# The own-token products of a two-layer decoder trunk in plain fp32, with the raw weights stationary

## The chip, the cores and the metric

The kernel runs on all 8 cores of one Trainium2 chip, each core on its own 64 of the 512 tokens, with no exchange between cores. The metric is the device time of the slowest core in microseconds. All arithmetic is fp32; where a fast product is wanted, an operand is split into a high and a low part of type fp32r, and three products (high-high, low-high, high-low) are added.

## What is computed

```python
for layer in range(2):
    h = h + 0.5 * swiglu(rms_norm(h, g_ffn1[layer]), w_ffn1_in[layer], w_ffn1_out[layer])
    u = rms_norm(h, g_mix[layer])
    if layer == 0: h = h + attn_mixer(u, w_attn_in, b_forget, w_attn_out)
    else:          h = h + pool_mixer(u, w_pool, pool_scale)
    h = h + 0.5 * swiglu(rms_norm(h, g_ffn2[layer]), w_ffn2_in[layer], w_ffn2_out[layer])
return rms_norm(h, g_final)[:, 16:]
```

Model width 1024, hidden width 2816, 16 meta tokens ahead of 512 tokens (528 in all). `attn_mixer` has 8 stick-breaking heads (a reverse cumulative sum of log-sigmoids instead of a softmax) and 8 forgetting heads (softmax with a decay), head size 64. `pool_mixer` takes trailing means over 2, 4, 8 and 16 tokens minus the token, in four groups of 256 channels, with a 256x256 map each.

## The kernel before

The weights are a stream of 300 units of 128x1024 fp32 (0.5 MB), fetched by SyncE in a fixed order (`fetch`) into numbered places: 13 of `raw`, from the end of the values 8 of `more_raw` (the space of x_hi and x_lo), and 9 of `kv_raw` (the space of keys and values), one after another as `pv_done` counts the pairs of heads that are through. `SLOT` gives each unit its place ahead of time, `LAST` the unit that had it before.

A unit of `SPLIT` is split into w_hi (ScalarE, L814) and w_lo (VectorE, L1054) in a ring of 4; its raw place is free after that. The stages, each a part of every engine's program, in this order:

- **First network** (units 0 to 67) over all 528 tokens in three blocks: `in_step` (L404) and the output product (L459), weights 128x128 stationary, 264 token columns moving, six products for each 128x128 block.
- **Keys** (68 to 75), likewise; between them the sums of squares (L394), the forget gates (L479) and the turning of the own 80 tokens of h to rows (L487).
- **Queries** (76 to 83), own 80 tokens only: 80 token columns stationary, 512 weight columns moving (L498), three fp32r products each.
- **Values** (84 to 91) over all tokens (L404), with the attention of pair m beside value product m: scores (`pair_scores`, L549, L555), masks, `stick_abs`, `stick_exp`, `stick_ln`, `sticks`, `fox_exp`, `fox_probs`, turning of the values (L523) and of the probabilities (L565), `weigh_values` (L579).
- **Projection** (92 to 99), `project`, L603: three units split, five plain fp32.
- **Two networks** `ffn(0)`, `ffn(1)` on 80 own tokens: `chunk_in` (L654) and `chunk_out` (L678), tokens stationary, 512 weight columns moving, hidden rows turned by `turn_hidden` (L664).
- **Pool** (2 units, plain): band product (L711), map (L722), and the move of the stream into two halves (L704, L734).
- **Last network** on 64 tokens, `last_in` (L759) and `last_out` (L780), plain fp32 from raw places, two products side by side in 64 stationary columns each. Then the last norm and the store.

The order in an engine is written out by hand; a wait on the semaphore of another engine's step holds back all that stands behind it.

Of the kernel before, what the change touches and what calls it, by code (L numbers as in the profile page):

```python
# [24 lines left out]
CORES = 8  # L25
# [12 lines left out]
CHUNK = 2 * P  # L38
NCH = FF // CHUNK
# [10 lines left out]
RAW = 13  # L50
MORE = 8
KV = 9
RING = 4
# [11 lines left out]
FFN_UNITS = 6 * NCH  # L65
# [4 lines left out]
LAST_TILES = (2, 2, 2, 2, 2, 1)  # L70
LAST_IN, LAST_OUT = [], []
_at = FFN_AT[2]
for _c, _n in enumerate(LAST_TILES):
    LAST_IN.append(_at)
    _at += DK * _n // 2
    if _c > 0:
        LAST_OUT.append(_at)
        _at += 2 * LAST_TILES[_c - 1]
LAST_OUT.append(_at)
K_ORDER = [4 * h + b for b in range(4) for h in range(2)]  # L80
O_SPLIT = 3
SPLIT = [u for u in range(POOL_AT) if not O_AT + O_SPLIT <= u < O_AT + DK]
# [8 lines left out]
COLS_A = D // 2  # L91
PART = COLS_A // 2
FIRST_UNITS = (0, 2, 5)
BEHIND = 2
G_FFN1, G_MIX, G_FFN2, G_FFN1B, G_MIXB, G_FFN2B = range(6)


BAND = KTILE
BANDS = len(WINDOWS) * BAND
C_IDENT, C_ONES, C_MASK, C_BAND, C_SEL = 0, P, 2 * P, 2 * P + 2 * Q, 2 * P + 2 * Q + BANDS  # L100
# [3 lines left out]
def in_unit(u0, j, i):  # L104

    return u0 + i if j == 0 else u0 + 4 + 6 * (j - 1) + i


def out_unit(u0, j, t):
    return u0 + 4 + 6 * j + 4 + t if j < NCH - 1 else u0 + FFN_UNITS - 2 + t  # L110


# [6 lines left out]
def split_when(pair):  # L119
    return V_AT + pair + 2 + RING if pair < DK - 2 else O_AT + 3 * (pair - DK + 2) + 2 + RING  # L120

# [3 lines left out]
_free += [(V_AT + DK - 1 + RING, RAW + s) for s in range(MORE)]  # L125
_free += [(split_when(KV_LAST[j]), RAW + MORE + j) for j in range(KV)]
for _u in range(UNITS):
    _at, _s = min(_free)
    _free.remove((_at, _s))
    _free.append((_u + 1, _s))  # L130
# [10 lines left out]
def trunk(nc, xT, weights, w_fg, b_fg, pad, gains_d, pool_scale, g_final, consts_d, out):  # L141
    ctx = ExitStack()
    with ctx:
# [8 lines left out]
        w_hi = sb("w_hi", [P, RING, UNIT], F32R)  # L152
        w_lo = sb("w_lo", [P, RING, UNIT], F32R)
        rinv = sb("rinv", [P, T])
        consts = sb("consts", [P, C_COLS])
        gains = sb("gains", [P, 6, DK])
# [8 lines left out]
        cols = sb("cols", [Q, 5])  # L165
        h_tok = sb("h_tok", [Q, D])
        o_hi = sb("o_hi", [P, O_SPLIT, Q], F32R)
        o_lo = sb("o_lo", [P, O_SPLIT, Q], F32R)
        o_all = sb("o_all", [P, DK, Q])

# [5 lines left out]
        final_row = sb("final_row", [P, COLS_A])  # L176
        scale_row = sb("scale_row", [P, COLS_A])
        sb("sums_rest", [P, 3 * T - 2 * COLS_A])

# [4 lines left out]
        e_buf = sb("e_buf", [Q, T], F32, mixing)  # L184
        cum = sb("cum", [Q, T], F32, mixing)
        probs = [sb(f"probs{i}", [Q, T], F32, mixing) for i in range(2)]
        sb("mixing_gap", [P, T], F32, mixing)
# [3 lines left out]
        q_tok = turned[0:Q, 0:D]  # L191

        last = ExitStack()
        x_last = sb("x_last", [P, 4, 2 * OWN], F32, last)
        x_pool = sb("x_pool", [P, 2, 4, OWN], F32, last)
        ph_last = sb("ph_last", [P, 2, 2, 2 * OWN], F32, last)
        last.close()
        px_hi = sb("px_hi", [P, DK, Q], F32R)
        px_lo = sb("px_lo", [P, DK, Q], F32R)
        xg = sb("xg", [P, DK, Q])  # L200
        sil = sb("sil", [P, 2, CHUNK])
        hid = sb("hid", [P, 2, CHUNK])
        ph_hi = sb("ph_hi", [P, 2, 2, Q], F32R)
        ph_lo = sb("ph_lo", [P, 2, 2, Q], F32R)
        band_s = sb("band_s", [Q, BANDS])
        fold = sb("fold", [P, OWN])
        norm = sb("norm", [P, 4])
        sb("mixing_rest", [P, 5 * T + 4 * NKT * Q - (3 * DK * Q + 4 * CHUNK + 8 * Q + BANDS + OWN + 4)])

# [16 lines left out]
        sb("kv_rest", [P, DK * PAIR - KV * UNIT])  # L226

        scratch = sb("scratch", [P, D])
        h_last = sb("h_last", [P, COLS_A])
        sb("attn_rest", [P, 3 * T + DK * Q - D - COLS_A])  # L230

# [8 lines left out]
        band = consts[0:Q, C_BAND:C_BAND + BANDS]  # L240
# [4 lines left out]
        landed = [sem(f"landed{i}") for i in range(RAW + MORE + KV)]  # L245
# [6 lines left out]
        rows_landed = sem("rows_landed")  # L252
# [11 lines left out]
        h_turned, h_tok_ready = sem("h_turned"), sem("h_tok_ready")  # L264
        q_out, q_turned, q_ready = sem("q_out"), sem("q_turned"), sem("q_ready")
# [11 lines left out]
        o_hi_ready, o_ready = sem("o_hi_ready"), sem("o_ready")  # L277
        out_done = sem("out_done")
        h_half = sem("h_half")
        x_turned, x_gained = sem("x_turned"), sem("x_gained")  # L280
        px_high, px_ready = sem("px_high"), sem("px_ready")
        squared, col_root, col_ready = sem("squared"), sem("col_root"), sem("col_ready")
        gu_silu, gu_hid = sem("gu_silu"), sem("gu_hid")
        fold_ready, moved = sem("fold_ready"), sem("moved")
        pool_x_ready, h_last_ready = sem("pool_x_ready"), sem("h_last_ready")
        last_turned, x_last_ready = sem("last_turned"), sem("x_last_ready")
        last_squared, last_summed = sem("last_squared"), sem("last_summed")
        last_root, last_rinv = sem("last_root"), sem("last_rinv")
        last_silu, last_hid = sem("last_silu"), sem("last_hid")
        last_ph_turned, last_ph = sem("last_ph_turned"), sem("last_ph")  # L290
        ph_turned, ph_high, ph_ready = sem("ph_turned"), sem("ph_high"), sem("ph_ready")
        band_ready, pooled = sem("band_ready"), sem("pooled")
# [5 lines left out]
        def raw_of(u):  # L298
            at = SLOT[u]
            if at < RAW:  # L300
                return raw[:, at, :]
            return more_raw[:, at - RAW, :] if at < RAW + MORE else kv_raw[:, at - RAW - MORE, :]
# [28 lines left out]
        def value_pair(i):  # L331
            return psum[2 if i == 1 else 0][:, :, 0:HALF]
# [12 lines left out]
        FFNS = [(FFN_AT[0], G_FFN2, Q, 2), (FFN_AT[1], G_FFN1B, Q, 4)]  # L345
        POOL_IN = 6
        JOINED = slice(400, 401)

        @block.sync
        def _(sp):  # L350
            def fetch(u):

                if LAST[u] is not None:
                    sp.wait_ge(*((lo_ready, RANK[LAST[u]] + 1) if LAST[u] in RANK else (unit_done, LAST[u] + 1)))
                elif RAW <= SLOT[u] < RAW + MORE:
                    sp.wait_ge(unit_done, V_AT + DK)
                elif SLOT[u] >= RAW + MORE:
                    sp.wait_ge(pv_done, KV_LAST[SLOT[u] - RAW - MORE] + 1)
                n = unit_cols(u)
# [10 lines left out]
            for e in range(2):  # L370
                sp.wait_ge(y_ready, e + 1)
                sp.dma_start(out[:, e * PART:(e + 1) * PART], scratch[0:OWN, e * PART:(e + 1) * PART]).then_inc(y_stored, 16)
            sp.wait_ge(y_stored, 64)

        @block.gpsimd
        def _(pool):
# [6 lines left out]
            pool.wait_ge(out_done, 2)  # L383
# [1097 lines left out]
```

## Time and profile before

| | us |
|---|---|
| median of 3 runs (lowest to highest) | 870.89 (869.45 to 871.53) |
| the profiled execution | 861.02 |
| its span, slowest core (all cores) | 859.2 (854.9 to 859.2) |
| TensorE busy | 816.3 (95%) |
| TensorE weight loads busy | 672.5 (78%) |
| VectorE, ScalarE busy | 470.4 (55%), 360.0 (42%) |
| moved by DMA | 160.90 MB, mean 187 GB/s |

Busy time is the union of the engine's instructions. A record of a matmul is longer than its turn on the engine, because matmuls overlap; the distance from one start to the next is what a stream of them costs. A plain fp32 product appears as two loads and two matmuls, an fp32r product or a transpose as one of each.

### The profile page before, as it was taken

The page shows a single profiled execution, that of the slowest core. Times are in us where ns is not written, and L with a number is a line of the kernel's source. Part 1 is how long each engine was busy: PE and PEld are TensorE (multiplying, and loading weights), DVE is VectorE, ACT ScalarE, POOL GpSimd, SP SyncE. Part 2 cuts the span into 40 slices and gives each one's busy share as a digit, 9 for nine tenths or more (in the row PEclk, how much of TensorE's full clock was granted, in tenths as well). Part 3 has the DMA queues.
Part 4 walks back from the last instruction along what each step waited for, and adds up shares of the span by engine and source line. Part 5 has one row for each costly group of instructions (what it writes and reads, how often), then busy time and mean ns, then how long its engine had stood idle before and what let it go on. Part 6 is the DMA issues. An engine that isn't in the chain of part 4 may idle for free.

```text
span 859.2 us, 13386 instructions; the slowest of 8 cores (854.9 to 859.2 us)
## 1 busy us (share of the span) xinstructions
PE 816.3 (95%) x5669; PEld 672.5 (78%) x5669; DVE 470.4 (55%) x571; ACT 360.0 (42%) x495; POOL 4.1 (0%) x12
## 2 busy tenths in 40 slices
PE   5999999999999999999999999999999999999765
PEld 4999999999999999999998888756665666642111
DVE  4754442344443344466536666759998999930001
ACT  5532221222221122244325444568888988821001
POOL 0000000000000000000000000000000000000000
PEclk9999999999999999999999999999999999999998
DMA  8943233233233213234136233699999999999995
GB/s 262 331 135 89 84 98 99 74 98 96 77 99 92 73 58 98 80 119 121 52 98 197 74 99 103 184 335 330 333 334 327 322 330 337 328 340 322 342 323 194
DMA packets 45306, 160.90 MB, mean 187 GB/s; under 512 B 5288, under 2 KB 5544, under 8 KB 45248
## 3 DMA queue, kind: packets, MB, share of 16 engines
q1 hardware_dynamic: 44800, 159.35, 58.0%
q8 instruction: 45, 0.74, 0.4%
q0 software_dynamic: 288, 0.57, 0.3%
q14 instruction: 13, 0.11, 0.0%
q10 hardware_dynamic: 160, 0.13, 0.0%
HBM read 159.77 MB, written 0.26 MB: 186 GB/s over the span
## 4 chain that ended last, share of the span: by engine, by line
PE 85%; DMA 10%; DVE 3%; ACT 1%; issue 1%; SPq 0%; DVEq 0%
PE pair L404 41%; PE pair L459 15%; PE pair L654 14%; PE pair L678 7%; DMA kv_raw<-weights 4%; DMA raw<-weights 3%; DMA more_raw<-weights 2%; PE pair L603 2%; PE pair L498 1%; PE pair L549 1%; PE pair L759 1%; PE pair L579 1%; PE pair L479 1%; PE pair L555 1%; DVE stats L1204 1%
## 5 line engine op out<-in xcount | busy, mean ns | idle before, releaser
L1054 DVE TENSOR_TENSOR w_lo<-raw,w_hi 128x1024 fp32r<-128x1024 f32 (+1 forms) x154 | 185.8, 1210 | 64.7 <-ACT w_hi L814 61.9
L404 PE MATMUL pair<-x_hi,w_hi 128*128 128x264 f32 x960 | 199.9, 289 | 14.7 <-DVE w_lo L1054 10.2
L814 ACT ACTIVATE w_hi<-raw 128x1024 fp32r<-128x1024 f32 (+1 forms) x154 | 160.5, 1043 | 105.4 <-PE pair L459 72.4
L404 PE MATMUL pair<-x_lo,w_hi 128*128 128x264 f32 x960 | 196.8, 287 | 0.0
L404 PE MATMUL pair<-x_hi,w_lo 128*128 128x264 f32 x960 | 195.8, 285 | 0.0
L404 PEld LDWEIGHTS pair<-x_hi,w_hi 128*128 128x128 f32 x960 | 150.3, 191 | 17.2 <-DVE w_lo L1054 11.6
L404 PEld LDWEIGHTS pair<-x_lo,w_hi 128*128 128x128 f32 x960 | 151.0, 190 | 0.0
L404 PEld LDWEIGHTS pair<-x_hi,w_lo 128*128 128x128 f32 x960 | 151.0, 191 | 0.0
L459 PE MATMUL pair<-hid_hi,w_hi 128*128 128x264 f32 x352 | 71.7, 285 | 0.0
L459 PE MATMUL pair<-hid_lo,w_hi 128*128 128x264 f32 x352 | 71.5, 285 | 0.0
L459 PE MATMUL pair<-hid_hi,w_lo 128*128 128x264 f32 x352 | 71.1, 283 | 0.0
L858 ACT ACTIVATE hid_hi<-hid_s 128x528 fp32r<-128x528 f32 x22 | 14.2, 646 | 103.7 <-DVE hid_s L1112 103.7
L654 PE MATMUL pair<-w_hi,px_hi 128*80 128x512 f32 x176 | 55.8, 398 | 1.7 <-DVE w_lo L1054 0.6
L459 PEld LDWEIGHTS pair<-hid_hi,w_lo 128*128 128x128 f32 x352 | 54.7, 189 | 0.0
L654 PE MATMUL pair<-w_lo,px_hi 128*80 128x512 f32 x176 | 54.7, 392 | 0.0
L459 PEld LDWEIGHTS pair<-hid_lo,w_hi 128*128 128x128 f32 x352 | 54.6, 188 | 0.0
L654 PE MATMUL pair<-w_hi,px_lo 128*80 128x512 f32 x176 | 54.4, 390 | 0.0
L459 PEld LDWEIGHTS pair<-hid_hi,w_hi 128*128 128x128 f32 x352 | 54.4, 189 | 0.0
L1054 DVE TENSOR_TENSOR w_lo<-kv_raw,w_hi 128x1024 fp32r<-128x1024 f32 x41 | 49.8, 1223 | 7.1 <-ACT w_hi L814 5.8
L1120 DVE SCALAR_TENSOR_TENSOR h<-pair,h 128x528 f32<-128x528 f32 x24 | 17.0, 708 | 53.9 <-PE pair L459 53.5
L855 ACT ACTIVATE silu_s<-gate_s 128x528 f32<-128x528 f32 x22 | 14.2, 647 | 75.3 <-DVE gate_s L1103 75.3
L814 ACT ACTIVATE w_hi<-kv_raw 128x1024 fp32r<-128x1024 f32 x41 | 43.3, 1057 | 2.2 <-PE pair L678 2.1
(176 smaller groups left out, 850.1 us busy)
## 6 DMA issues: line engine op xcount, KB each, us to landing
raw<-weights SPq DMA_DIRECT2D x178, 512.0 KB, 11.1
kv_raw<-weights SPq DMA_DIRECT2D x59, 512.0 KB, 18.8
more_raw<-weights SPq DMA_DIRECT2D x55, 512.0 KB, 18.5
raw<-weights SPq DMA_DIRECT2D x8, 384.0 KB, 3.5
h<-xT SPq DMA_DIRECT2D x8, 264.0 KB, 9.5
consts<-constants SPq DMA_DIRECT2D x1, 752.0 KB, 11.2
scale_row<-pool_scale POOLq DMA_DIRECT2D x2, 128.0 KB, 7.1
final_row<-g_final POOLq DMA_DIRECT2D x2, 128.0 KB, 8.7
```

What stands on the lines that cost most here:

```text
L404: mm = nc.tensor.matmul(psum[at][:, e, 0:HALF], w[:, blk], a[:, k, e * HALF:(e + 1) * HALF], start=(k == 0 and w is whi and a is x_hi), st ...
L459: mm = nc.tensor.matmul(psum[u % 4][:, e, 0:HALF], w[:, blk], a[:, l, e * HALF:(e + 1) * HALF], start=(l == 0 and w is whi and a is hid_hi ...
L479: mm = nc.tensor.matmul(psum[3][0:NH, e, 0:HALF], w[:, at], a[:, k, e * HALF:(e + 1) * HALF], start=(k == 0 and w is wf_hi and a is x_hi), ...
L498: mm = nc.tensor.matmul(psum[2][0:Q, e, :], a[:, k, 0:Q], w[:, e * 512:(e + 1) * 512], start=(k == 0 and a is x_hi and w is whi), stop=(k ...
L603: mm = nc.tensor.matmul(psum[0][0:Q, e, :], a, w[:, at], start=m == i == 0, stop=m == DK - 1)
L654: mm = nc.tensor.matmul(psum[1][0:n, c % 2, :], a[:, k, 0:n], w[:, at], start=(k == 0 and a is px_hi and w is whi), stop=(k == DK - 1 and ...
L678: mm = nc.tensor.matmul(psum[0][0:n, e, :], a[:, c % 2, t, 0:n], w[:, at], start=(begin and a is ph_hi and w is whi), stop=(end and w is wlo))
L814: nc.scalar.activation(w_hi[:, i % RING, 0:n], raw_of(v)[:, 0:n], ACT.Copy).then_inc(hi_ready, 1)
L855: nc.scalar.activation(silu_s[:, :], gate_s[:, :], ACT.Silu).then_inc(silu_ready, 1)
L858: nc.scalar.activation(hid_hi[:, l, :], hid_s[:, :], ACT.Copy).then_inc(hid_hi_ready, 1)
L1054: nc.vector.tensor_tensor(w_lo[:, i % RING, 0:n], raw_of(v)[:, 0:n], w_hi[:, i % RING, 0:n], ALU.subtract).then_inc(lo_ready, 1)
L1120: nc.vector.scalar_tensor_tensor(two(h[:, m, :]), pair(u % 4), 0.5, two(h[:, m, :]), ALU.mult, ALU.add)\
```

## The change

- Every unit from the queries on, but for the values, is used raw: 128x128 of it stationary in plain fp32, the own tokens (80, in the last network 64) moving. Products come out with channels on partitions, so the turnings of h, of the queries and of the hidden rows, and the moves of the stream, are gone. Eight column blocks accumulate in one PSUM tile, which VectorE clears first (`q_clear`, `out_clear`).
- The networks work by hidden tiles of 128 (`hidden_in`, `hidden_out`): 22 in each of three equal nets. The norm's sums come from products with ones (`own_sums`).
- Only the first network, keys and values are split, with a ring of 3.
- The places: 16 raw, 8, 11, 6 in the ring's space after the values, 1 in the space of the sums: 42.
- The 8 value products follow one another; pairs 0 to 3 have their scores within values 4 to 7, pairs 4 to 7 come between the projection's units.
- The pool is four window sums on VectorE; rows of scale and gain come with the gains, not by DMAs of GpSimd.

```diff
-RAW = 13
+RAW = 16
 MORE = 8
-KV = 9
-RING = 4
+KV = 11
+RING = 3
...
+VALUE_IN = (0, 2, 0, 2, 0, 2, 0, 0)
+VALUE_TURNED = (0, 2, 0, 2, 0, 2, 0, 0)
+WEIGHED_AFTER = (V_AT + 6, V_AT + 7, O_AT, O_AT + 2, O_AT + 3, O_AT + 4, O_AT + 5, O_AT + 6)
+SPLIT = [u for u in range(O_AT) if not Q_AT <= u < V_AT]
...
+def let_go(u):
+
+    return (SPLIT[RANK[u] - RING] if RANK[u] >= RING else -1) + 1 if u in RANK else u + 1
...
-_free += [(V_AT + DK - 1 + RING, RAW + s) for s in range(MORE)]
-_free += [(split_when(KV_LAST[j]), RAW + MORE + j) for j in range(KV)]
+_free += [(V_AT + DK, RAW + s) for s in range(MORE)]
+_free += [(WEIGHED_AFTER[KV_LAST[j]] + 1.5, RAW + MORE + j) for j in range(KV)]
+_free += [(V_AT + DK, RING_AT + s) for s in range(2 * RING)]
+_free += [(K_AT + 6.5, SUMS_AT)]
 for _u in range(UNITS):
...
                 if LAST[u] is not None:
                     sp.wait_ge(*((lo_ready, RANK[LAST[u]] + 1) if LAST[u] in RANK else (unit_done, LAST[u] + 1)))
-                elif RAW <= SLOT[u] < RAW + MORE:
+                elif RAW <= SLOT[u] < RAW + MORE or RING_AT <= SLOT[u] < SUMS_AT:
                     sp.wait_ge(unit_done, V_AT + DK)
...
+            pe.wait_ge(q_clear, 1)
+            pe.wait_ge(x_mix_ready, 1)
...
+                    mm = nc.tensor.matmul(own_columns(2, m, Q), w[:, m * P:(m + 1) * P], x_mix[:, k, :],
+                                          start=False, stop=k == DK - 1, skip_group_check=True)
                 mm.then_inc(unit_done, 1)
 
...
             def project(m):
 
...
-                        mm.then_inc(out_done, 1)
+                    pe.wait_ge(out_clear, 1)
+                for d in range(DK):
+                    mm = nc.tensor.matmul(own_columns(0, d, Q), w[:, d * P:(d + 1) * P], o_all[:, m, :],
+                                          start=False, stop=m == DK - 1, skip_group_check=True)
                 mm.then_inc(unit_done, 1)
 
-            for i in range(DK):
-                values(i)
-                pair_scores(i)
-                turn_values(i)
-                if i >= 1:
-                    turn_probs(i - 1, 1)
-                    turn_probs(i - 1, 0)
+            values(0)
+            values(1, (2, turn_values, 0))
+            values(2, (2, turn_values, 1))
+            values(3, (2, turn_values, 2))
+            values(4, (2, turn_values, 3), (5, pair_scores, 0))
+            values(5, (2, turn_values, 4), (5, pair_scores, 1))
+            values(6, (2, turn_values, 5), (5, turn_probs, 0), (6, pair_scores, 2))
+            turn_probs(1)
+            turn_values(6)
+            weigh_values(0)
+            values(7, (5, pair_scores, 3))
+            turn_probs(2)
+            turn_values(7)
+            weigh_values(1)
             project(0)
+            pair_scores(4)
+            turn_probs(3)
+            weigh_values(2)
             project(1)
             project(2)
-            weigh_values(DK - 2)
+            pair_scores(5)
+            turn_probs(4)
+            weigh_values(3)
             project(3)
+            pair_scores(6)
+            turn_probs(5)
+            weigh_values(4)
             project(4)
...
+            def hidden_in(s, l):
+
...
+                for part in range(2):
+                    w = landed_raw(gate_unit(u0, l) + part)
+                    at = part * Q
+                    for k in range(DK):
+                        if l == part == 0 and k % 4 == 0:
+                            pe.wait_ge(x_own_ready, 2 * s + k // 4 + 1)
+                        mm = nc.tensor.matmul(psum[1][:, l % 2, at:at + n], w[:, k * P:(k + 1) * P], x_own[:, k, 0:n],
+                                              start=k == 0, stop=k == DK - 1, skip_group_check=True)
+                    mm.then_inc(unit_done, 1)
...
+            def hidden_out(s, l):
+
...
+                    pe.wait_ge(out_clear, s + 2)
+                for d in range(DK):
+                    mm = nc.tensor.matmul(own_columns(0, d, n), w[:, d * P:(d + 1) * P], hid[:, l % 2, 0:n],
+                                          start=False, stop=l == FT - 1, skip_group_check=True)
                 mm.then_inc(unit_done, 1)
...
+            def masks(m):
                 mask(m, 0)
                 mask(m, 1)
                 fox_max(m)
-                values_out(m)
-                sticks(m)
+
+            queries()
+            for i in range(4):
+                before_result_of(V_AT + i)
+                values(i)
+                before_result_of(V_AT + i + 1)
+                values_out(i)
+            for m in range(4):
+                masks(m)
+                values(m + 4)
+                stick_sum(m)
+                values_out(m + 4)
+                stick_scan(m)
                 fox_probs(m)
...
+            clear(0).then_inc(out_clear, 1)
+            for m in range(4, DK):
+                masks(m)
+                stick_sum(m)
+                stick_scan(m)
+                fox_probs(m)
...
+            def net(s, norm):
+                u0, n = NETS[s]
...
+                    nc.vector.tensor_tensor(gu_s[:, l % 2, :, 0:n],
+                                            psum[1][:, l % 2, 0:2 * Q].rearrange("p (a q) -> p a q", a=2)[:, :, 0:n],
+                                            each_token(rinv_own, n, 2), ALU.mult).then_inc(scaled_ready, 1)
+                    dve.wait_ge(gu_silu, c + 1)
+                    if l >= 2:
+                        dve.wait_ge(unit_done, out_unit(u0, l - 2) + 1)
+                    nc.vector.tensor_tensor(hid[:, l % 2, 0:n], gu_s[:, l % 2, 1, 0:n], sil[:, l % 2, 0:n],
+                                            ALU.mult).then_inc(hid_own, 1)
...
```

## Rows read from the trace of the kernel before

**Rows 1.** The page's part 2: 40 slices of 21.5 us.
```profile
DMA  8943233233233213234136233699999999999995
GB/s 262 331 135 89 84 98 99 74 98 96 77 99 92 73 58 98 80 119 121 52 98 197 74 99 103 184 335 330 333 334 327 322 330 337 328 340 322 342 323 194
```

**Rows 2.** Stage windows of core 1, busy us and instructions of each engine.
```profile
core 1: us, PE busy (x) PEld busy (x) DVE busy (x) ACT busy (x) POOL busy (x), PEclk, DMA share, GB/s
30.75:108.80 78.05, 78.05 (x644) 78.05 (x643) 39.90 (x44) 24.00 (x30) 0.00 (x0) 1.00 0.45 138
...
548.10:851.70 303.60, 281.29 (x1302) 153.56 (x1302) 195.20 (x227) 176.75 (x232) 2.12 (x4) 0.99 0.99 326
```

**Rows 3.** The chain that ended last: start us, us, what.
```profile
30.75 78.09 PE pair L404 x642
...
431.81 0.87 PE pair L487 x8
432.68 23.35 PE pair L404 x192
456.04 11.15 PE pair L498 x48
...
567.40 0.69 DVE h_tok L1264
...
756.83 0.70 DVE h_tok L1264
...
767.41 3.60 PE pair L759 x16
```

**Rows 4.** The chain's close.
```profile
833.90 17.76 DMA more_raw<-weights
...
855.85 0.40 DVEq L143
```

**Rows 5.** Transposes: a timeline row; then ns min/median/max of 128-column loads.
```profile
485.69 0.86 PE L565 MATMUL pair<-consts,probs 80*112 80x80 f32 x10
...
L635 PEld LDWEIGHTS pair<-consts,h_tok x16: 138/141/143, 567.3 to 663.1; 80*128 80x128 f32 x16
```

**Rows 6.** Loads of L711: core 1 with a window's clock, then core 2.
```profile
760.27 1.86 PEld L711 LDWEIGHTS pair<-band_s,h_tok 80*128 80x128 f32 x16 [1.81 <-DVE band_s L1309]
...
L711 PEld LDWEIGHTS pair<-band_s,h_tok x16: 186/192/192, 760.3 to 761.9; 80*128 80x128 f32 x16
...
760.38:761.49 1.11, 1.11 (x12) 1.00 0.98 365
...
L711 PEld LDWEIGHTS pair<-band_s,h_tok x12: 327/333/333, 758.0 to 760.3; 80*128 80x128 f32 x12
...
758.10:760.80 2.70, 2.70 (x13) 2.53 (x12) 0.42 (x1) 0.00 (x0) 0.00 (x0) 0.50 1.02 340
```

**Rows 7.** Groups by form, plain loads: busy us, mean ns of one.
```profile
L404 PEld LDWEIGHTS pair<-x_lo,w_hi 128*128 128x128 f32 x960 | 151.0, 190 | 0.0
...
L759 PEld LDWEIGHTS pair<-raw,x_last 128*64 128x64 f32 x80 | 5.0, 136 | 16.0 <-DMA raw<-weights 11.2 <-issue 4.5
```

**Rows 8.** Groups by form of VectorE, columns as in rows 7.
```profile
L1054 DVE TENSOR_TENSOR w_lo<-raw,w_hi 128x1024 fp32r<-128x1024 f32 x146 | 178.2, 1224 | 60.9 <-ACT w_hi L814 58.0
...
L1240 DVE TENSOR_TENSOR xg<-pair,gains 128x320 f32<-128x320 f32 x4 | 2.0, 488 | 0.3 <-PE pair L635 0.2
```

**Rows 9.** Chain pieces of one pair of heads; then its last VectorE step, timeline.
```profile
494.25 1.05 PE pair L549 x8
495.30 0.65 PE pair L555 x4
...
501.80 0.84 PE pair L579 x20
...
500.15 0.70 DVE L1196 TENSOR_TENSOR e_buf<-pair,cum 80x528 f32<-80x528 f32 x1
```

**Rows 10.** Window of core 7, columns as in rows 2.
```profile
578.00:757.00 179.00, 177.56 (x745) 114.92 (x744) 156.75 (x165) 139.06 (x167) 2.10 (x4) 0.89 1.00 333
```

More of the change, by code:

```diff
@@ L802, in _ @@
+            net(2, 3)
+            own_sums(4, OWN)
         @block.scalar
@@ L1044, in _ @@
+            net(0, 0)
+            net(1, 1)
+            own_norm(2, Q)
+            net(2, 3)
+            own_norm(4, OWN)
         @block.vector
@@ L1136, in _ @@
             column_rinv(1)
+            for e in range(2):
+                x = nc.vector.memset(psum[2][:, e, 0:4 * Q], 0.0)
+            x.then_inc(q_clear, 1)
+            nc.vector.tensor_tensor(x_mix[:, :, :], h[:, :, 0:Q], gains[:, G_MIX, :].unsqueeze(2).to_broadcast([P, DK, Q]),
+                                    ALU.mult).then_inc(x_mix_ready, 1)
             keys(0)
@@ new lines, in _, with clear @@
+            for m in range(4):
[4 more added lines that the diff above has]
+                stick_scan(m)
+                fox_probs(m)
+                before_result_of(V_AT + m + 5)
+            dve.wait_ge(v_ready, DK)
+            def clear(at):
+                for e in range(2):
+                    x = nc.vector.memset(psum[at][:, e, 0:4 * Q], 0.0)
+                return x
+            clear(0).then_inc(out_clear, 1)
@@ new lines, in _, with own, each_token, each_row @@
+            for m in range(4, DK):
[3 more added lines that the diff above has]
+                fox_probs(m)
+            def own(at, e, n):
+                return psum[at][:, e, 0:4 * Q].rearrange("p (m q) -> p m q", m=4)[:, :, 0:n]
+            def each_token(row, n, tiles):
+                return row[:, 0:n].unsqueeze(1).to_broadcast([P, tiles, n])
+            def each_row(which, at, n):
+                return gains[:, which, at].unsqueeze(2).to_broadcast([P, at.stop - at.start, n])
@@ new lines, in gain_half, with add_product @@
+            def gain_half(norm, e, which, n):
+                at = slice(4 * e, 4 * e + 4)
+                dve.wait_ge(h_half, 2 * norm + e + 1)
+                return nc.vector.tensor_tensor(x_own[:, at, 0:n], h_own[:, at, 0:n], each_row(which, at, n), ALU.mult)
+            def add_product(norm, n, factor):
+                for e in range(2):
+                    at = slice(4 * e, 4 * e + 4)
+                    nc.vector.scalar_tensor_tensor(h_own[:, at, 0:n], own(0, e, n), factor, h_own[:, at, 0:n],
+                                                   ALU.mult, ALU.add).then_inc(h_half, 1)
@@ new lines, in _ @@
+            for s, (factor, which) in enumerate(((1.0, G_FFN2), (0.5, G_FFN1B))):
+                dve.wait_ge(unit_done, NETS[s][0])
+                add_product(s, Q, factor)
+                for e in range(2):
+                    gain_half(s, e, which, Q).then_inc(x_own_ready, 1)
+                clear(0).then_inc(out_clear, 1)
+                net(s, s)
+            dve.wait_ge(unit_done, POOL_AT)
+            add_product(2, Q, 0.5)
+            for e in range(2):
+                gain_half(2, e, G_MIXB, Q).then_inc(pool_step, 1)
```

819 lines of the change are left out of this document (246 added, 573 removed).

## The prediction

> **What bounds the kernel now.** I read the time slices first [rows 1]. TensorE shows nine tenths or more almost throughout, but its busy share counts overlapping, modelled ends, so it doesn't say who is late. The DMA line does: after some 550 us it stands at nine tenths, at 320 to 340 GB/s, to the end; before that it is at two to four tenths. The stage windows [rows 2] give both sides: 138 GB/s in the first network, with TensorE busy all the time, and 326 GB/s with a DMA share of 0.99 from 548.1 to 851.7 us, with TensorE busy 281 of 304. So there are two kernels in one. Up to the last value product TensorE sets the pace, in products of 264 columns: 642 in 78.09 us, 0.1216 us each [rows 3]. After it the 8 x_hi/x_lo places come free and the transfers set the end: the chain closes with a transfer that lands at 851.7, then 7.5 us of last sums and store [rows 4]. Counting through the table of places, 113 of the 300 units (0.524 MB each) have been asked for before the last value product ends at 548.1; the other 187 land by 851.7, 1.62 us each. From the rate alone a unit is 0.524 MB / 326 GB/s = 1.61 us.
>
> The question for the change is then: how long does TensorE need for a unit of the new kind? If it is under 1.61 us, the end still hangs on transfers and only the moment of the last value product matters. If it is over, TensorE takes over for 200 units.
>
> **What a unit costs TensorE.** Before, a unit of ffn() is 6 products of 512 columns (three fp32r products for each half), or, in the last network, 2 in plain fp32 with 64 token columns stationary. After, every unit from the queries on (except the values) is 8 plain products, 128x128 of the raw weights stationary and 80 (last network 64) token columns moving. The trace records a plain fp32 product as two loads and two matmuls, a turning by transpose as one: the 8 products of L711 are 16 records. So a unit is 16 records.
>
> The trace has no 128x128 by 80 plain product. The bounds of one record:
> - From below: the moving side. Ten transposes that move 80 columns take 0.86 us with the last one's end, 0.23 of it beyond its turn, so (0.86 - 0.23) / 9 = 0.070 us each [rows 5]. By that a unit is 1.12 us.
> - From above: L711, the only plain fp32 product with 128 stationary columns and few moving (64). Its 16 loads take (1.86 - 0.19) / 15 = 0.111 us each at a granted clock of 1.00 [rows 6], though 64 columns need less moving time than 80. It is the load that is late: on core 2, with the clock at 0.50 (1.2 GHz), 12 of the same loads start within 758.0 to 760.3, 0.21 us apart [rows 6]. By that a unit is 16 x 0.112 = 1.79 us, and the number of moving columns doesn't matter up to about 130.
>
> Which of them is the new product nearest to? The length of a load's record tells: a plain load of 128 columns is 190 to 192 ns, at L404 (128 rows) and L711 (80 rows) alike, one of 64 columns 136; but a transpose's load of 128 columns is only 141 [rows 5, 6, 7]. So the slow part goes with the plain load and its columns, (190 - 136) / 64 = 0.84 ns a column or 0.108 us for 128, and not with the rows. The new loads are plain and 128 wide. The products of L404 have the same loads, hidden under 0.1216 us of 264 moving columns. The change swaps the sides: it makes the weights the stationary operand, and 128 columns are loaded for every 80 moved. I take 0.112.
>
> A rule of the Trainium skill says the same and stands against the change: TensorE: Matmul & The Clock Gate, section LDWEIGHTS, gives columns / 1.2 in ns, 107 ns for 128 columns whatever the rows; as an estimate a unit would be 1.71 us by it, against 1.79 by the row, and the trace agrees to 5 ns. [...]
>
> **Stage by stage, in the profiled execution's time** (span 859.2, core 1):
> - Up to the keys: nothing but a ring of 3 for 4, still two units ahead of a product of 5.84 us (48 x 0.1216), against 1.22 us for the low half of a split [rows 8] and about as much for the high one: hidden. If that cover were gone, each of 84 units would show up to 2.4 us. The transposes of h at L487 go: -0.9, so the keys end at 456.0 - 0.9 = 455.1 [rows 3]. The extra clear and x_mix on VectorE (some 1.5 us) sit under the second key product.
> - Queries: 64 products, 128 records, 14.3 us for 11.15 before [rows 3]: end 469.4.
> - Values: 384 products of 0.1216 = 46.7. Up to the end of the last one stand 7 turnings of values (0.8 each), 4 score groups (1.7), 4 probability turnings (0.7) and one weighing (0.85) [rows 9]: 16.1. Waits: the chain from scores to stick_read takes 494.25 to 500.85, 6.6 us [rows 9]; before two more VectorE copies stand in it, and next scores come after 8.3 us, so I add 1.4 us once. End 469.4 + 46.7 + 16.1 + 1.4 = 533.6, call it 534: 14 us earlier than 548.1.
> - Four pairs of heads are left. Per pair TensorE has scores 1.7, turnings 1.4, weighing 0.85 and now 1.8 for a projection unit; the chain is 6.2 to 6.6 with nothing between. Projection 0 also waits for out_clear, which VectorE issues only after pair 3's fox_probs. Written out in the new order, the score groups of pairs 4 to 7 start about 8, 16, 22 and 29 us after the values end, and the last projection ends at 42 (before: 567.4 - 548.1 = 19.3 [rows 3]). End 576. Adding the product and the gain (about 1.7: the 128x320 forms are 0.49 each [rows 8]): nets start at 578, where they start at 569 now.
> - Three nets: 66 units x 1.79 + 1.8 of own_sums = 119.9 each, 360 in all. The chain scale, silu, multiply (about 1.3 us from forms of 0.3 to 0.5 us) lies under the next 3.6 us of gate and up products. Between nets 0 and 1: 1.7. The pool part, with four dependent window sums: 12, against some 10 now (757.5 to 767.4) [rows 3].
> - End: 16 records of sums, root, a reciprocal wider than now, store in pieces of 256 B: 8, against 7.5 [rows 4].
>
> Sum: 578 + 360 + 1.7 + 12 + 8 = 960 us of span, 101 over 859.2. The transfers alone would be over at 534 + 190 x 1.61 = 840, since 110 units are asked for by then; 42 places instead of 30 let them run farther ahead of an engine that doesn't ask for them. The profiled execution took 861.0, 1.8 over its span; the median of the runs is 870.9, 1.1% above it. If that gap scales, the sum gives 972, if it lies in the transfers alone, 962. I predict 967.
>
> **Rivals.**
> - *The moving side sets the pace* (0.070 us, the other sign). For it: transposes do so with the same number of columns loaded, and so do the 64-column plain products of L579. Against it: L711 and the length of plain 128-column loads. Then a unit costs 1.12 us, the values end at 529, and transfers stay the bound: 529 + 306 + 8 = 843 span, 845 to 854 timed. It decides below 0.085 us a record: there 200 units end with the old kernel. Chance 7%.
> - *The clock is held down in the nets.* A load goes with the clock (0.111 and 0.21 us). Core 7 was granted 0.89 from 578 to 757 [rows 10], and hid it, being bound by transfers; the new nets have no such cover. At 0.89, 374 us of nets and queries become 420: 1006 span, about 1013. Against it: core 1 was granted 1.00 in the first network, where TensorE issues without a gap [rows 2], and the new stream moves columns only 67 of 112 ns. Chance 26%.
> - *The 1.2 GHz level over long stretches*, as between the last units' stages now: all nets at 0.21 us would cost 340 us more. The level fell before where TensorE stood idle; in the nets it wouldn't. With other misfortunes 5%.
> - *The transfers starve in the long attention end*, since 14 places open at once and the rest only with pv_done and projections: 14 units last 22 us, and the next places open at 3, 8 and 12 us, ahead of need. Even 20 us of starving would stay under the 120 us by which TensorE is later. It changes no outcome; it is in the first case.
>
> **Numbers.** The forecast (load-bound, clock near 1) has 62%; its own range is 948 to 985: 0.108 instead of 0.112 us over 3,456 records takes 14 off, an attention end longer by 10 or a bit of lower clock adds. With most of the clock case, 948 to 1015. A difference of 0.2% is about what can be told from none. Slower by more 92%, within 1%, faster 7%.
>
> **What would show it.** A load in the nets every 0.112 us, 1.79 us a unit, DMA share in the nets below 1 (0.88), no wait for landed weights there; queries 14.3 us; the last value product near 534; last projection near 576. Wrong if records are 0.07 us apart, if units wait for transfers, or if the granted clock in the nets is far from 1.

## The result, and the profile after

Over four runs of each on one chip the changed kernel takes a median of 1326.96 us (1322.96 to 1355.57), the kernel before 871.21 (869.45 to 873.78). The ratio is 1.5234, 95% interval 1.514 to 1.5328. One of the changed kernel's four, 1355.57 us, is a slow run (cores 6 and 7 at a mean granted clock of 0.66 instead of 0.70), and the ratio leaves it out. The forecast was slower, 967 us, range 948 to 1015. The direction came out and the size did not: 360 us are missing in the forecast.

The page of the changed kernel, its head and slices (a slice is 33.0 us; compare [rows 1]):

```profile
span 1320.9 us, 17625 instructions; the slowest of 8 cores (1314.4 to 1320.9 us)
PE 1283.5 (97%) x7904; PEld 1266.6 (96%) x7904; DVE 322.2 (24%) x517; ACT 208.1 (16%) x349; POOL 2.0 (0%) x8
PE   6999999999999999889999999999999989999998
PEclk9899999999999999755555555555555555555555
DMA  6822222222232351655444444354444434420000
```

The DMA line, nine tenths to the end before, stands at four tenths, and transfers are over long before the end. TensorE is busy everywhere, now at half its clock: 5 from 560 us to the end. The stages on core 6, the slowest (columns as in [rows 2]; the last but two is the granted clock):

```profile
462.05:476.30 14.25, 14.25 (x129) 14.25 (x129) 1.93 (x2) 1.06 (x1) 0.00 (x0) 1.00 0.76 214
476.30:538.20 61.90, 60.87 (x510) 56.92 (x510) 31.62 (x55) 19.45 (x37) 0.00 (x0) 1.00 0.24 79
538.20:544.00 5.80, 2.29 (x35) 1.76 (x33) 5.28 (x10) 1.88 (x6) 0.00 (x0) 0.92 0.58 172
544.00:605.54 61.54, 56.87 (x346) 48.15 (x346) 17.67 (x32) 20.00 (x51) 0.00 (x0) 0.53 0.67 223
607.00:830.00 223.00, 222.99 (x1046) 223.00 (x1046) 13.97 (x48) 7.71 (x25) 0.00 (x0) 0.50 0.48 157
837.50:1060.00 222.50, 222.50 (x1044) 222.50 (x1044) 13.73 (x47) 7.30 (x24) 0.00 (x0) 0.50 0.47 151
1076.00:1310.00 234.00, 234.00 (x1099) 234.00 (x1098) 15.20 (x54) 9.35 (x27) 0.00 (x0) 0.50 0.18 59
```

The first row is the queries, 128 records in 14.25 us at 1.00. The last three are the nets: the same kind of product without a gap, 1046 records in 223 us, 0.213 us each. Where did the clock go? The timeline of TensorE around the first projection (start, us, engine, line; in brackets the idle time and what ended it):

```profile
539.69 0.91 PE L556 MATMUL pair<-turned,kv 112*64 112x80 f32 x20
544.05 3.67 PE L568 MATMUL pair<-o_all,raw 128*128 128x80 f32 x16 [3.45 <-DVE pair L1059]
547.66 0.73 PE L519 MATMUL pair<-kv,q_t 64*80 64x264 f32 x2
```

TensorE stands idle for 3.45 us until VectorE has cleared the sums of the projection (L1059), behind its work for the fourth pair of heads. All eight cores have this idle place, 3.45 us long, and on all eight the level drops to 0.50 within 1.7 to 4.7 us of its start: on core 6 at 543.1, on the others between 537.7 and 541.2. On core 6 it is back for one stretch of 3.4 us at 563.6, and is 0.50 from 567.0 to the end. Three cores never have it back, the others for one or two such stretches; from 575.1 us on it is 0.50 on every core. In the chain an l of a net (one hidden tile: a gate, an up and an output unit) is one row, gate and up, and then 3.4 us of output product:

```profile
1092.99 6.83 PE pair L630 x32
1103.23 6.83 PE pair L630 x32
1113.47 6.83 PE pair L630 x32
```

10.24 us for an l of three units, 3.41 a unit, where 1.79 was forecast. The whole difference to the forecast span of 960, on core 6: last value product 538.2 instead of 534 (+4); attention's end 67.3 us instead of 42 (+25); three nets of 229 instead of 120 (+327); pool 16.0 instead of 12 and the end 9.5 instead of 8 (+5). These make 361, as the spans do (1320.9 - 960).

### The profile page after: what moved, and what is told of

It is laid out like the page before. It is cut to its first block, busy times and chain, and to the rows that moved or that the text cites. A ratio compares the mean times of both kernels' runs of the same rounds, so it can differ in the third digit from the quotient of the medians.

```text
span 1320.9 us, 17625 instructions; the slowest of 8 cores (1314.4 to 1320.9 us)
## 1 busy us (share of the span) xinstructions
PE 1283.5 (97%) x7904; PEld 1266.6 (96%) x7904; DVE 322.2 (24%) x517; ACT 208.1 (16%) x349; POOL 2.0 (0%) x8
## 3 DMA queue, kind: packets, MB, share of 16 engines
q8 instruction: 62, 1.02, 0.3%
## 4 chain that ended last, share of the span: by engine, by line
PE 95%; DVE 2%; DMA 1%; ACT 1%; issue 0%; SPq 0%; DVEq 0%; ACTq 0%
PE pair L630 34%; PE pair L377 26%; PE pair L642 17%; PE pair L432 10%; PE pair L568 2%; PE pair L615 1%; DMA raw<-weights 1%; PE pair L472 1%; PE pair L519 1%; PE pair L556 1%; PE pair L665 1%; PE pair L452 0%; PE pair L498 0%; PE pair L537 0%; DVE w_lo L870 0%
## 5 line engine op out<-in xcount | busy, mean ns | idle before, releaser
L630 PE MATMUL pair<-x_own,raw 128*128 128x80 f32 (+1 forms) x784 | 174.6, 421 | 1.5 <-DVE x_own L1083 1.5
L630 PEld LDWEIGHTS pair<-x_own,raw 128*128 128x128 f32 x784 | 171.4, 333 | 1.7 <-issue 1.7
L630 PE MATMUL pair<-x_own,kv_raw 128*128 128x80 f32 (+1 forms) x544 | 122.3, 421 | 1.5 <-DVE x_own L1083 1.5
L630 PEld LDWEIGHTS pair<-x_own,kv_raw 128*128 128x128 f32 x544 | 119.6, 333 | 1.7 <-issue 1.7
L870 DVE TENSOR_TENSOR w_lo<-raw,w_hi 128x1024 fp32r<-128x1024 f32 (+1 forms) x84 | 100.6, 1198 | 63.9 <-ACT w_hi L684 63.6
L684 ACT ACTIVATE w_hi<-raw 128x1024 fp32r<-128x1024 f32 (+1 forms) x84 | 86.4, 1029 | 140.5 <-PE pair L432 72.4
L630 PE MATMUL pair<-x_own,more_raw 128*128 128x80 f32 (+1 forms) x432 | 95.3, 421 | 0.0
L630 PEld LDWEIGHTS pair<-x_own,more_raw 128*128 128x128 f32 x432 | 94.0, 333 | 0.0
L642 PE MATMUL pair<-hid,raw 128*128 128x80 f32 (+1 forms) x400 | 90.3, 421 | 0.0
L642 PEld LDWEIGHTS pair<-hid,raw 128*128 128x128 f32 x400 | 88.2, 333 | 0.0
L630 PE MATMUL pair<-x_own,ring_raw 128*128 128x80 f32 (+1 forms) x304 | 67.3, 421 | 0.0
```

The lines of the kernel that those rows point to most:

```text
L630: mm = nc.tensor.matmul(psum[1][:, l % 2, at:at + n], w[:, k * P:(k + 1) * P], x_own[:, k, 0:n], start=k == 0, stop=k == DK - 1, skip_grou ...
L642: mm = nc.tensor.matmul(own_columns(0, d, n), w[:, d * P:(d + 1) * P], hid[:, l % 2, 0:n], start=False, stop=l == FT - 1, skip_group_check ...
L684: nc.scalar.activation(w_hi[:, i % RING, 0:n], raw_of(v)[:, 0:n], ACT.Copy).then_inc(hi_ready, 1)
L870: nc.vector.tensor_tensor(w_lo[:, i % RING, 0:n], raw_of(v)[:, 0:n], w_hi[:, i % RING, 0:n], ALU.subtract).then_inc(lo_ready, 1)
```

## The experiments

Three explanations had to be told apart. A: the nets' stream of 128-column loads and few moving columns doesn't get the 2.4 GHz level, whatever came before. B: the level was lost at an idle place, and a stream keeps the level that it enters with. C: the lower level is a power limit, and more work would make it worse. Each run below is a changed copy of the changed kernel, unless it says otherwise. The kernel before took 859 to 861 us (medians) beside them.

**1. A burst before the first net.**

```
+            for _ in range(12):
+                nc.tensor.matmul(psum[3][:, 0, :], ident, consts[:, 0:512], start=True, stop=True, ...)
             net(0, 0)
```

> Adds 12 plain fp32 products of 512 columns just before the first net's first unit; nothing else changes. Theory A (the level is decided by what the stream itself does, and the nets' stream of 128-column loads with 80 or 64 moving columns is at 1.2 GHz whatever came before): the granted clock may rise to 1.00 during or just behind the burst, then falls to 0.50 again within the first net; an l of a net stays at 10.24 us but for the first few, span 1320 + 5 to 10 us for the burst, less a few us, so 1310 to 1335. Theory B (history: the level was lost at the idle gap in the attention end, and a stream without gaps keeps the level that it enters with): after the burst the clock is 1.00, an l of the first net takes 5.4 us, so the net 120 us instead of 230; if the level is lost again between nets the span is about 1210, if it is not, about 970.

Measured: 1220.4 us. Windows of core 3, where the three nets are rows 1, 2 and 3:

```profile
610.00:729.50 119.50, 119.50 (x1072) 119.46 (x1070) 13.14 (x45) 8.82 (x25) 0.00 (x0) 1.00 0.86 281
732.00:958.00 226.00, 226.00 (x1068) 226.00 (x1067) 13.46 (x46) 8.82 (x25) 0.00 (x0) 0.50 0.49 154
968.00:1203.00 235.00, 235.00 (x1104) 235.00 (x1103) 15.09 (x54) 9.35 (x27) 0.00 (x0) 0.50 0.18 59
```

The very stream that ran at 0.50 runs at 1.00 through the first net, 1072 records in 119.5 us, 0.1115 us each, with no help after the burst. Then TensorE is idle for 1.47 us between nets 0 and 1, and the level is gone at 733.5:

```profile
731.33 1.98 PE L630 MATMUL pair<-x_own,kv_raw 128*128 128x80 f32 x16 [1.47 <-DVE x_own L1090]
```

The place is 1.47 us long on all eight cores. Cores 1, 3 and 4 lose the level there, with spans of 1212.7 to 1218.4; cores 0, 2, 5, 6 and 7 keep it, with spans of 1105.6 to 1109.3. In the two other executions of this run three cores are late too, and not the same three. The five that keep it lose it behind the next net, 1.9 to 2.5 us after the start of an idle place of 1.48 us ahead of the sums of squares (core 0: idle from 854.8, 0.50 from 857.2), and before the longer one of 4.1 us ahead of the pool. The last net is at 0.50 everywhere; here nets 1 and 2 of core 0:

```profile
735.00:854.00 119.00, 119.00 (x1067) 119.00 (x1067) 13.94 (x48) 8.81 (x25) 0.00 (x0) 1.00 0.85 286
863.00:1099.00 236.00, 235.70 (x1104) 235.59 (x1104) 15.79 (x56) 9.36 (x27) 0.00 (x0) 0.50 0.17 58
```

So B is right on holding, and A on one thing: at 0.50 the stream didn't bring the level back in some 470 us (core 3, nets 1 and 2).

**2. More moving columns under the same loads.**

```
-   ... psum[1][:, l % 2, at:at + n],    w[:, k * P:(k + 1) * P], x_own[:, k, 0:n]
+   ... psum[1][:, l % 2, at:at + WIDE], w[:, k * P:(k + 1) * P], x_own[:, k, :]     # WIDE = 112, zeros from column 80 on
```

> The own-token products of the nets move 112 columns (the last 32 or 48 are zeros) under the same loads of 128 columns; the loads still set the pace of a record, so that at one level nothing in the nets costs more. Theory A: with more of the array's time in products the level comes back to 1.00 in the nets, an l takes 5.4 us instead of 10.24, and the span is 960 to 990. Theory B (history): the level at the entry of the first net is 0.50 as before, and nothing raises it: span 1315 to 1330. Theory C (what holds the clock down is power: more work in the array makes it no better): also 1315 to 1330, or more.

In the last net 16 of the 48 added columns hold leftovers, not zeros; nothing reads their results. Measured: 995.5 us. Work was added and a quarter of the time went away. Core 0, from the attention's end to the last net:

```profile
549.80:604.00 54.20, 49.88 (x308) 42.76 (x308) 16.96 (x33) 18.04 (x48) 0.00 (x0) 0.50 0.63 215
609.00:725.00 116.00, 116.00 (x1041) 116.00 (x1040) 13.15 (x45) 8.85 (x25) 0.00 (x0) 1.00 0.94 288
728.00:847.00 119.00, 119.00 (x1068) 119.00 (x1068) 13.92 (x47) 8.85 (x25) 0.00 (x0) 1.00 0.94 286
850.00:867.00 17.00, 12.89 (x62) 12.71 (x62) 7.37 (x17) 1.16 (x3) 0.00 (x0) 0.51 0.26 94
868.00:984.00 116.00, 116.00 (x1042) 116.00 (x1041) 11.95 (x45) 8.56 (x25) 0.00 (x0) 1.00 0.35 107
```

The level comes back by itself 3.5 us into the first net, and 5 us into the last, after the fall ahead of the pool. The idle place of 1.47 us between nets 0 and 1 is still there, and no core loses the level at it. A record still takes 0.1115 us: the load sets it. C, as stated, is out.

**3. One 512-column product behind each l.**

> Adds one plain fp32 product of 512 columns behind each l of the nets (126 in all), which costs some 0.43 us each at 2.4 GHz and 0.85 us at 1.2 GHz (from the moving rate of the 512-column products of the kernel before). Theory A: the level comes back to 1.00, an l takes 5.4 + 0.45 us, the span is 1010 to 1030, some 300 us less although work is added; or it comes back for part of the nets and the span lies between. Theories B and C: 0.50 throughout, an l takes 11.1 us, span about 1320 + 126 x 0.85 = 1425.

The edit puts one burst product behind each hidden_out from l = 1 on. It is 63 products (126 records), where the expectation counted 126, and one costs 0.85 us at full clock, not 0.43 (run 7 shows why). Measured: 1082.8 us. On core 0 the level is 0.50 for 35 us of the first net, then 1.00 to 757.9; lost at each of the next edges, it is back 20 and 34 us later. On cores 4 and 5 it outlasts the 1.47 us between nets 0 and 1, on the other six it is lost there. The level does come back, as A asks, but less quickly than in run 2, so that the time lies between A's 1010 to 1030 and the 1425 of B and C.

**4. Operands swapped.** Tokens stationary, 128 columns of weights moving; the same number of records. What the nets compute is not the reference's here.

> In the nets' own-token products the two operands change places: the tokens (80 or 64 columns) are stationary and the raw weights (128 columns) move. The number of products and of records is the same; the result of the nets comes out transposed and is not the reference's, as the activation that follows reads the same places as before. Theory A: the products now take more of the array's time (128 moving columns a record instead of 80 or 64) and the loads less; the level comes back to 1.00, a record takes 0.107 to 0.115 us, span 950 to 980. Theories B and C: level 0.50, the records at 0.213 us, span 1310 to 1330.

Measured: 987.9 us, a record every 0.109 us, the level back 4.4 us into the first net on core 0, and kept on all cores over the 1.47 us between nets 0 and 1. As in run 2.

**5. Bursts at every edge of the nets.** 12 of run 1's burst products, dense(12), ahead of nets 0 and 1 and of the pool's products, dense(6) ahead of the sums behind net 1 and of net 2.

> Bursts of 512-column plain fp32 products at every edge where TensorE stood idle: 12 ahead of the first net, 12 ahead of the second, 6 ahead of the sums of squares behind it, 12 ahead of the pool's products, 6 ahead of the last net. Theory A (as the four runs before leave it: the nets' stream keeps the level that it enters with, high or low, and the level is lost where TensorE stands idle at an edge): the granted clock is 1.00 from the first burst (about 604 us) to the end, each net takes 120 us, and the span is 604 + 3 x 120 + 5 + 5 + 15 + 8, about 1000 us. Rival: the stream itself loses the level after some time even without an idle gap; then the level falls inside a net, and the span is 1050 to 1200 us.

Measured: 1019.7 us. On core 0 the clock is 1.00 from 602.1 to 1008.2 without a break, and on the other cores for as long:

```profile
534.60:602.00 67.40, 58.24 (x352) 48.49 (x351) 23.20 (x45) 21.76 (x55) 0.00 (x0) 0.57 0.70 228
611.00:730.00 119.00, 119.00 (x1068) 119.00 (x1067) 13.12 (x45) 8.81 (x25) 0.00 (x0) 1.00 0.91 280
730.00:1006.00 276.00, 276.00 (x2270) 258.78 (x2268) 36.86 (x118) 20.24 (x57) 0.00 (x0) 1.00 0.58 181
```

With the idle places at the edges filled, the nets and the bursts between them held the level for 406 us. No core loses it inside a net, and in run 1 every loss in this part comes within 4 us of the start of an idle place; so the rival, a stream that loses it by itself, did not show in any stretch tried. The longest of them without a burst is 244 us (run 1, core 0, from the burst's end at 613.6 to 857.2, over the one idle place of 1.47 us). The span, 1017.9 at most, is 18 us over the expectation, whose 5 us for an edge is half of the 10.3 us that a burst of 12 takes at full clock.

**6. The attention's end as well.** project(0) behind pair_scores(4), and fill(4), 192-column products, at seven places. The fills overwrite part of the projection's sums.

> The edges as in the run before, and the attention's end besides: the first projection is moved behind the scores of the fifth pair of heads, and seven groups of 4 small plain fp32 products (192 columns, 0.16 us each at 2.4 GHz) stand between its steps. Theory A (the level fell at the 3.4 us without a product ahead of the first projection, and 25 us of the 67 us of the attention's end are the lower level): the clock stays at 1.00 from 534 us on, or falls only for a few us; the attention's end takes 45 us instead of 67, the span is 970 to 980 us. Rival: the attention's end waits for ScalarE and VectorE whatever the clock; it takes 60 us or more also at 1.00, and the span stays within 5 us of the run before.

Measured: 1010.5 us. Core 0 is at 0.50 for only 6.9 us; from the last value product (535.3) to the last projection (587.5) it takes 52 us instead of 67, with 28 fills among it, four of which take 1.44 us at full clock (554.56 to 556.00), some 11 us in all:

```profile
534.00:549.00 15.00, 12.86 (x94) 11.52 (x94) 9.58 (x18) 6.49 (x17) 0.00 (x0) 0.77 0.74 223
549.00:587.40 38.40, 34.84 (x357) 30.58 (x356) 13.26 (x24) 16.65 (x44) 0.00 (x0) 1.00 0.83 282
```

Less the fills that is 41, against 42 forecast; it is a lower bound, since some fills stand where TensorE would have waited. Five other cores fell once more: core 3 was at 0.50 from 580.7 to 594.4, behind 0.9 us without a product. Core 6 never fell until its last products, over the same places. The span of 1008.7 misses the expected 970 to 980: it fell by 9 us from run 5 (14 on core 0), as the fills take 11 us of the gain themselves; the bursts at the edges, some 43 us on core 0, are in both runs.

**7. Tokens stationary and wide.** A version that was meant to beat both: gate and up as 256 moving columns, the output product and the projection as 512, results turned back by transposes.

```
+   nc.tensor.matmul(psum[1][0:n, l % 2, 0:256], x_own[:, k, 0:n], w[:, kk * 256:(kk + 1) * 256], ...)
+   nc.tensor.matmul(psum[0][0:n, e, :], hid[:, l % 2, 0:n], w[:, e * 512:(e + 1) * 512], ...)
```

> The nets and the projection with the operands the other way round and wide: the tokens (80 or 64 columns) are stationary, the raw weights move, 256 columns at a time for gate and up and 512 for the output, in the same plain fp32 products and the same 42 places; results come out by token and are turned back by transposes. Queries and values as in the changed kernel. A unit costs TensorE 4 records x 0.213 us = 0.85 us instead of 16 x 0.112 = 1.79 at full clock, and 1.7 us at half clock. Theory A (loads of 128 columns, not plain fp32, made the nets slow, and their stream could not bring the clock back): the level comes back to 1.00 in the first net, the nets go by the transfers again (1.62 us a unit), the last weights land near 840 us, span 845 to 860 us: as fast as the kernel before, or up to 2% faster. Rival (plain fp32 itself holds the clock down at this utilisation): level 0.50 in the nets, 1.71 us a unit on TensorE, span 900 to 930 us.

Measured: 977.4 us, 1.1367 times the kernel before (1.1348 to 1.1386). The level was back before the first net, but a unit did not cost 0.85 us. The loads of 256-column products stand 0.216 us apart, those of 512-column ones 0.43 (621.30, 621.51, 621.73, 622.16): twice what the expectation took. A plain fp32 record moves its columns at half the rate of one column a cycle, 256 in 0.216 us, so a unit is 4 x 0.43 = 1.7 us with the tokens stationary and 16 x 0.1115 = 1.79 with the weights. The DMA share says which side is late, TensorE still:

```profile
589.00:700.00 111.00, 110.43 (x440) 63.56 (x438) 13.15 (x44) 9.44 (x23) 0.00 (x0) 1.00 0.90 295
```

Plain fp32 at full clock is slower than the transfers (1.62 us a unit) either way round; six fp32r products of 512 columns, 0.232 us each in L498 [rows 3] and so 1.39 us a unit, are not.

**8. The kernel before with the new order of the attention alone.** All else, nets, queries, ring of 4 and 30 places, as before; the projection in plain fp32, tokens stationary.

> The kernel before, with one part of the change alone: the attention in the changed kernel's order (eight value products in a row, four pairs of heads left for the projection, two buffers each for the two kinds of weights), all eight projection units in plain fp32 with the tokens stationary. Queries, the three nets, the ring of 4 and the 30 raw places stay as before. Theory A (the order is worth what the prediction says, and what ruined the change is the nets' stream of plain products alone): the last value product ends 10 to 14 us earlier (534 to 538 us instead of 548), the transfers start as much earlier, and since they set the end the span is 845 to 853 us instead of 859: ratio 0.985 to 0.995. Rival 1: the longer attention end (about 42 us from the last value product instead of 19) makes TensorE the bound of the nets, which then end no earlier: ratio 0.998 to 1.01. Rival 2: the clock falls to 0.50 in the attention end as in the changed kernel and the products of 512 columns bring it back; then the same as rival 1, some 5 us worse.

Measured: 903.2 us, ratio 1.0499 (1.0485 to 1.0513). The last value product ends at 532.2 to 539.4 us, for 545.3 to 548.1 in the kernel before: the order does give 10 us. But the transfers stand still meanwhile. Core 3, the attention's end, and core 5's transfer queue, what it waited for in 480 to 640 us (total, times, longest):

```profile
537.00:563.00 26.00, 21.48 (x151) 11.43 (x150) 13.72 (x25) 14.76 (x35) 0.00 (x0) 0.87 0.00 1
```

```profile
SPq L368 <- DVE w_lo L1095: 121.9, 20, 65.8
```

In the table of places the queue came to a place whose unit is split only in the attention's end, ahead of the 8 that come free with the values. That was a slip of this experiment. It is mended in the next.

**9. The same with the places in the right order.** One number of the planner changed (free at O_AT + 7.5 for the first four units of the net).

> As the kernel before it (the changed order of the attention alone, in the kernel before), with one number of the table of places mended: the first four units of the first net are split late, in the attention's end, and their places were planned as if they came free early, so that the transfer queue stood from 525 to 562 us behind them, ahead of the 8 places that come free with the last value product. Now those 8 come first. Theory A (the order gains what the transfers can use): they start with the last value product at 532 to 539 us; 106 of 300 units have been asked for by then against 113 in the kernel before, since fewer pairs are weighed and their places are still held; 194 x 1.62 = 314 us, so the last weights land at 846 to 853 and the span is 855 to 862, ratio 0.995 to 1.005. Rival: the transfers starve again in the 42 us of the attention's end, since places come free only with the weighings and projections; 15 to 25 us are lost, ratio 1.02 to 1.03.

Measured: 874.7 us, ratio 1.0168 (1.0154 to 1.0183): slower, though by less than 2%, and nearer to the rival's 1.02 to 1.03 than to A's 0.995 to 1.005. The rival's mechanism is what the trace shows. Core 0, from before the last value product on:

```profile
535.00:560.00 25.00, 20.47 (x141) 10.53 (x139) 13.26 (x25) 14.39 (x33) 0.00 (x0) 0.86 0.91 301
560.00:590.00 30.00, 24.59 (x172) 13.93 (x172) 18.80 (x29) 17.01 (x41) 0.00 (x0) 0.89 0.60 214
590.00:640.00 50.00, 50.00 (x228) 32.45 (x227) 46.96 (x50) 42.41 (x50) 0.00 (x0) 1.00 1.00 330
```

The first 8 places feed the queue for 25 us, then it has a DMA share of 0.60 for 30 us, waiting for weighings (18.2 us in 530 to 590) and projections (17.9), where the kernel before has 0.99 over the whole rest [rows 2]. Twelve us of transfers are lost there, and at the last value product's end 7 units fewer had been asked for (106 for 113). TensorE gains 10 us and the transfers, which set the end, lose more.

**10. The changed kernel with what costs nothing.** Run 2, with project(0) moved behind pair_scores(4).

> The changed kernel with 112 moving columns in the nets (as in the second run) and the first projection moved behind the scores of the fifth pair of heads; no product is added. Theory A (with the clock held, the changed kernel costs what the prediction's sum says, 960 us of span): the clock comes back soon after 548 us, the attention's end takes 45 to 50 us, each net 120 us, and the span is 965 to 985 us. Rival: without the small products the attention's end stays at 0.50 to about 600 us, as in the second run, and the span is 990 us.

Measured: 991.8 us, ratio 1.1528 (1.1512 to 1.1543). The rival: the move takes the wait of 3.45 us away, but TensorE is then idle for 2.03 us from 534.0 (core 0), the level falls at 536.1 and stays at 0.50 to 604.4. All eight cores fall there. The move gave some 4 us of span (990.0 for 993.6). No version tried here beats the kernel before; the best with plain nets is run 7.

## Why the prediction was wrong

- **Bound before; transfers set its end.** Right, and run 9 agrees: 10 us gained on TensorE gave nothing once transfers had lost more.
- **A unit is 16 records at 0.112 us, the load late.** Right at 2.4 GHz. Queries 128 records in 14.25 us (14.3 forecast); the nets of runs 1, 2 and 5 0.1115 us; an undisturbed net takes 119.8 us (run 1, core 3: 610.0 to 729.9), forecast 119.9. 112 columns instead of 80 changed nothing, 128-column loads did. The moving-side rival (0.070) is out. The prediction's estimate of 1.71 us a unit, by the columns / 1.2 of the Trainium skill's TensorE: Matmul & The Clock Gate, section LDWEIGHTS, agrees with the trace to 5% at full clock; at 0.50 the same load takes 0.213 us against its 0.107, and there the measurement decides.
- **Values at 534.** Measured 531.7 to 535.6 on seven cores and 538.2 on core 6. There the first long run of products began 3.5 us later than in the kernel before and took 80.84 us for 78.09 [rows 3], at a granted clock of 0.81 from 29.0 to 61.3 us, which the prediction had for no stage ahead of the nets:

```profile
34.26 80.84 PE pair L377 x642
```

- **Attention's end 42 us.** Measured 67.3, nearly all of it at 0.50; at least 41 with the level held (run 6, fills taken off). The working fits the clock it took. It named the wait for out_clear, the 3.45 us at which the clock was lost, but did not ask what that wait does to the clock.
- **Three nets of 119.9 us.** This is the failed step. The prediction wrote of the 1.2 GHz level: "The level fell before where TensorE stood idle; in the nets it wouldn't." The first half was right. The second missed that the level can be lost before the nets and not come back in them. Its evidence for 1.00 in a gapless stretch came from products of 264 and 512 moving columns; streams of 112, 128 and 256 to 512 brought the level back in runs 2, 4 and 7. The new stream of 80 and 64 under 128-column loads holds what it gets and didn't raise it, in some 470 us (run 1) nor in 750 (the changed kernel). The case was priced, "340 us more", and measured 327; with the attention's end it is all but 9 us of the miss. It was given 5%, other misfortunes included, when the kernel had in its path the very kind of idle place that had cost the clock before, at 762.3 us on core 1 for 3.4 us.
- **The partial level (0.89, 26%).** Didn't occur in the nets; 0.50 did.
- **Transfers alone over at 840.** Not seen here, since TensorE was late throughout. Run 9 shows that 30 places starve in the new attention end (12 us lost); whether 42 would was not tried with nets fast enough to tell.

Shown by runs: that the level is kept by the stream once it has it, and lost at the nets' edges unless they are filled (1, 5), that the stream's own make decides whether it returns (2, 3, 4), that with the level held the span is near 1000 us and not 1320. That the wait of 3.45 us alone cost the level in the attention's end is not shown: it comes first on all eight cores, but run 10, without it, fell at the next place of 2.03 us. Left open: why five cores of run 1 kept the level over an idle place of 1.47 us and three lost it; and what in a stream the chip goes by, since runs 2, 3 and 4 raise moving columns, busy product time and work at once.

## What to carry to other kernels

A product's price from a row has the clock of that row in it. When a change replaces wide products by narrow ones under full loads, ask twice: is the level high when the stream begins, and would this stream bring it back if it is not? Here 32 more moving columns under the same loads cost nothing at a given level and did bring it back (run 2). Look for every idle place ahead of it, also those that cost 2 us by themselves, and price the case that the level stays low to the end. And before moving work to "later", see which buffers it holds: a kernel bound by transfers pays for a late release, not for a late engine.

## What the hardware did that was not expected

- A stream can keep TensorE busy without a gap through whole nets (223 of 223 us) and stay at 1.2 GHz, for some 750 us in all, and the same stream, once at 2.4 GHz, stays there for 244 us (run 1, core 0) and, with bursts at its edges, for 406 (run 5). Adding work (32 or 48 columns a product, run 2) took 327 us of span away.
- A plain 128-column load takes 0.1115 us a record at 1.00 and 0.213 at 0.50: it goes with the clock. The moving side of a plain fp32 product becomes the slower one only with wide products: 256 columns in 0.216 us a record, at 1.00.
- Short idle places were enough to lose the level in some cases and not in others, and the stream around them has a part in it. The same 1.47 us between nets 0 and 1 lost it on 3 of 8 cores in run 1 and on 6 of 8 in run 3, but on none in runs 2 and 4, with more moving columns. The 2.03 us of run 10 lost it on all eight; the same place in run 6 on seven.
